# A squared decay by exponential or by product, and the engine of the state copies, in a hybrid encoder layer

## What was changed

For the first two tiles the second exponential of `gex`, exp(2 log a), which ScalarE computed from the tanh, becomes the product a·a on GpSimd, written over the same buffer. In all nine tiles the copy of the scan's last column to the state goes from VectorE to GpSimd. The cost that the scheduler books for each follows from the helper called (`act`: 170 + 0.833 n + 80 per pointer operand; `dve`: 150 + 1.04 n; `pool`: 200 + 2.2 n, in ns).

```diff
@@ gex(c)
                     act(lambda e: e.activation(out=A, in_=E, func=AF.Exp, scale=hcn[:, c:c + 1], bias=hcn[:, c:c + 1]), nt,
                         [("chE", j), ("hcn",)], [("chA", j)], ptr=2, table="exp")
-                    act(lambda e: e.activation(out=E, in_=E, func=AF.Exp, scale=cneg[:, c:c + 1], bias=cneg[:, c:c + 1]), nt,
-                        [("chE", j), ("cneg",)], [("chE", j)], ptr=2, table="exp")
+                    if M == 2:
+                        pool(lambda e: e.tensor_tensor(out=E, in0=A, in1=A, op=ALU.mult), nt, [("chA", j), ("chE", j)], [("chE", j)])
+                    else:
+                        act(lambda e: e.activation(out=E, in_=E, func=AF.Exp, scale=cneg[:, c:c + 1], bias=cneg[:, c:c + 1]), nt,
+                            [("chE", j), ("cneg",)], [("chE", j)], ptr=2, table="exp")
@@ scan(c)
                     dve(lambda e: e.tensor_tensor_scan(out=chI[:, j, 0:np_], data0=chA[:, j, 0:np_], data1=chI[:, j, 0:np_],
                                                        initial=hst[:, c:c + 1], op0=ALU.mult, op1=ALU.add), np_,
                         [("chA", j), ("chI", j), ("hst", c)], [("chI", j)], per=2.2)
-                    dve(lambda e: e.tensor_copy(out=hst[:, c:c + 1], in_=chI[:, j, np_ - 1:np_]), 1, [("chI", j)], [("hst", c)])
+                    pool(lambda e: e.tensor_copy(out=hst[:, c:c + 1], in_=chI[:, j, np_ - 1:np_]), 1, [("chI", j)], [("hst", c)])
```

## What the kernel has to compute

```python
def rglru(x, h0, w_a, b_a, w_x, b_x, lam):
    xh = x.reshape(B, T, N_RNN_HEADS, RNN_HEAD_DIM)
    r = sigmoid(einsum('bthi,hij->bthj', xh, w_a) + b_a)
    i = sigmoid(einsum('bthi,hij->bthj', xh, w_x) + b_x)
    log_a = -8.0 * r * softplus(-lam)
    a = exp(log_a)
    mult = sqrt(-expm1(2.0 * log_a))          # sqrt(1 - a^2)
    u = mult * (i * x)
    h[t] = a[t] * h[t-1] + u[t]               # per channel, along time
    return h, h[:, -1]

def layer(x, ...):
    xn = rmsnorm(x, g_pre_mix)
    xa, ga, u, v, gates = split(xn @ w_in)    # 1024 -> 6144 columns
    hseq, h_last = rglru(causal_conv(xa), h0, ...)
    o_a = (hseq * gelu(ga)) @ w_br_a
    o_b = (gelu(u) * spatial_gate(layernorm(gelu(v)), w_s, b_s)) @ w_br_b
    g_a, g_b = split(sigmoid(gates))
    x = x + rmsnorm((g_a * o_a + g_b * o_b) @ w_out)
    gate, up = split(rmsnorm(x) @ w_ffn_in)   # 1024 -> 2 x 2816
    return x + rmsnorm((silu(gate) * up) @ w_ffn_out)
```

## Baseline

| | |
|---|---|
| time, median of three | 2086.51 us (2083.87 to 2179.25) |
| profiled execution, its own time | 2085.36 us |
| its span, slowest core | 2083.8 us (cores: 2072.5 to 2083.8) |
| TensorE matmul busy | 2051.6 us, 98% |
| VectorE busy | 1194.1 us, 57% |
| ScalarE busy | 920.5 us, 44% |
| GpSimd busy | 359.1 us, 17% |
| chain that ended last | PE 92%, DMA 3%, DVE 2%, ACT 1%, POOL 1% |

### Its profile

How to read it: one execution, slowest core, us unless ns; L and a number is a source line. 1 busy time by engine, 2 the same in 40 slices (tenths; PEclk the granted TensorE clock), 3 DMA queues, 4 the chain that set the end, 5 groups by cost and what they waited for, 6 DMA issues and landing times.

```text
span 2083.8 us, 34649 instructions; the slowest of 8 cores (2072.5 to 2083.8 us)
## 1 busy us (share of the span) xinstructions
PE 2051.6 (98%) x10729; PEld 1016.0 (49%) x10729; DVE 1194.1 (57%) x1887; ACT 920.5 (44%) x1556; POOL 359.1 (17%) x728
## 2 busy tenths in 40 slices
PE   8999999999999999999999999999999999999998
PEld 3444444444444444444454455545565555455554
DVE  4788477624784267843666258624872688345243
ACT  5488467214761256512662157313742484133111
POOL 3211243102311122001210032002200221121000
PEclk9999999999999999999999999999999999999999
DMA  9965669998578874776654475547666746685562
GB/s 203 175 138 104 175 180 216 191 214 248 172 183 188 231 240 132 194 195 206 222 186 159 152 258 187 191 144 231 223 215 203 249 149 203 229 258 183 195 204 81
DMA packets 113670, 401.41 MB, mean 193 GB/s; under 512 B 14089, under 2 KB 14097, under 8 KB 113490
## 3 DMA queue, kind: packets, MB, share of 16 engines
q1 hardware_dynamic: 96786, 340.43, 49.4%
q0 software_dynamic: 16272, 57.68, 17.4%
q10 hardware_dynamic: 432, 1.09, 0.2%
HBM read 403.26 MB, written 53.54 MB: 219 GB/s over the span
## 4 chain that ended last, share of the span: by engine, by line
PE 92%; DMA 3%; DVE 2%; issue 1%; ACT 1%; POOL 1%; ACTq 0%; DVEq 0%; POOLq 0%; SPq 0%
PE ps L788 64%; PE ps L1384 14%; PE ps L1282 5%; PE ps L1078 5%; PE ps L969 1%; DMA wring<-wall 1%; DMA xin<-xp 1%; PE ps L684 1%; PE ps L1397 1%; PE ps L1141 1%; DMA x<-xp 1%; ACT ffT L678 0%; DVE chI L1008 0%; DVE xcf L951 0%; ACT ffT L669 0%
## 5 line engine op out<-in xcount | busy, mean ns | idle before, releaser
L788 PE MATMUL ps<-xnT,wring 128*128 128x512 bf16 (+2 forms) x5696 | 1154.1, 359 | 6.1 <-DVE hst L1011 3.3
L788 PEld LDWEIGHTS ps<-xnT,wring 128*128 128x128 bf16 x5696 | 553.5, 98 | 555.0 <-issue 17.2
L1384 PE MATMUL ps<-wring,ffT 128*128 128x512 bf16 x1364 | 295.9, 379 | 0.0
L1363 ACT ACTIVATE sgt<-ps 128x512 f32<-128x512 f32 (+2 forms) x198 | 109.6, 555 | 390.4 <-PE ps L788 370.2
L1367 DVE SCALAR_TENSOR_TENSOR sgt<-sgt,ps 128x512 f32<-128x512 f32 (+2 forms) x198 | 125.2, 632 | 200.1 <-PE ps L788 194.6
L1384 PEld LDWEIGHTS ps<-wring,ffT 128*128 128x128 bf16 x1364 | 133.4, 98 | 160.7
L951 DVE SCALAR_TENSOR_TENSOR xcf<-xa,vecs_sb,xcf 128x512 f32<-128x512 f32 (+2 forms) x240 | 162.9, 679 | 25.6
L1369 DVE SCALAR_TENSOR_TENSOR ffT<-sgt,ps 128x512 bf16<-128x512 f32 (+2 forms) x198 | 125.9, 636 | 38.9 <-PE ps L788 34.7
L500 POOL DMA_DIRECT2D wring<-wall x113 | 64.4, 572 | 423.6 <-PE ps L788 277.9
L656 POOL TENSOR_SCALAR stats<-stats 128x1 f32<-128x1 f32 (+1 forms) x132 | 37.1, 281 | 534.4 <-ACT ffT L669 440.4
L1407 ACT ACTIVATE sgt<-ps 128x512 f32<-128x512 f32 x66 | 38.6, 593 | 193.8 <-PE ps L1384 182.1
(11 more groups left out here) (165 smaller groups left out, 2088.9 us busy)
## 6 DMA issues: line engine op xcount, KB each, us to landing
wring<-wsc SPq DMA_DIRECT2D x473, 512.0 KB, 4.6
wring<-wall POOLq DMA_DIRECT2D x107, 512.0 KB, 10.8
wsc<-wring SPq DMA_DIRECT2D x68, 512.0 KB, 8.8
x<-xp SPq DMA_DIRECT2D x31, 512.0 KB, 7.7
yp<-x SPq DMA_DIRECT2D x29, 512.0 KB, 7.1
xin<-xp SPq DMA_DIRECT2D x28, 512.0 KB, 6.8
wring<-wsc SPq DMA_DIRECT2D x12, 256.0 KB, 2.8
wring<-wall POOLq DMA_DIRECT2D x6, 256.0 KB, 6.6
```

Source lines behind the costliest of these rows:

```text
L788: mm(lambda e, k=k: e.matmul(ps[:, b, 0:nt], lhsT=wv[:, k, m * 128:(m + 1) * 128], rhs=rhsT[:, k, 0:nt], start=(k == 0), stop=(k == NCH - ...
L1363: act(lambda e: e.activation(out=sgt[:, i, 0:nt], in_=ps[:, b, 0:nt], func=AF.Tanh, scale=0.5), nt, [("ps", b)], [("sgt", i)])
L1384: mm(lambda e, j=j, kk=kk, b=b, PT=PT, col=col: e.matmul(ps[:, b, :], lhsT=ffT[:, j, col:col + 128], rhs=wv[:, kk, :], start=(j == 0), sto ...
```

## Forecast, written ahead of the run

The prediction took TensorE to bound the kernel where the change acts. It put the sum at 3 us won and 1 us lost, from 2086.5 to 2084 us, with a range of 2072 to 2100 us.

## Timing with the edit

The edit hardly moved the run time (-0.37%).

The changed kernel takes 2077.9 us at the median, against 2085.3 us before: a ratio of 0.9963, 95% interval 0.9953 to 0.9973, so 7 to 8 us faster. The sum of the prediction, 3 us won and 1 us lost, had the sign right and a third of the size.

The account below looks back on a forecast made before the run.

Parts of the forecast that it names:

- 3 us won and 1 us lost: Whole kernel: the forecast's sum of gains and losses, taking it from 2086.5 to 2084 us.
- TensorE bounds the kernel here, and what is left to win is small: First two tiles' gate work: TensorE busy 49.55 and 49.65 of 50 us, ScalarE 42.5 and 39.9 us.
- 0.8 us of idle time, 2.9 us in the window behind, and some matmuls that only fill waits: TensorE in the first two tiles' gate windows (0.8 us idle) and the window after (2.9 us); filler matmuls given no size.
- Removing 13 us of ScalarE and 11 us of VectorE takes perhaps 2 us of waits out of the first tiles: First tiles: of 24 us leaving both engines nearly nothing lies on the path, perhaps 2 us of waits.
- A wait of 3.3 us behind the state copy can vanish: The one wait for VectorE's work: it can vanish, winning up to 3.3 us, or become one on GpSimd.
- Products hold up the weight loads on GpSimd, for 1 us: GpSimd's queue: products waiting for exponentials delay weight loads, already queued 4.5 us in all; 1 us lost in the sum.
- The scheduler redoes all later work, which can't be priced; it widens the range: All work after the change: its order is redone by the scheduler; no size given, only a wider range.

## Looking back

### Why the prediction was right in sign and short in size

**The main cause.** The kernel became 7 to 8 us faster because other booked costs made its list scheduler emit the first tiles' work in another order, in which TensorE waits less at two handovers: ahead of the projections that need the last scans, and ahead of the transposes that need ScalarE's scaled rows. The time in which TensorE did nothing useful fell from 5.5 to 2.5 us at the first and from 5.6 to 1.9 us at the second. With the product and the copies moved to GpSimd but the old order of all instructions kept, the kernel took 0.9999 (0.9987 to 1.0010) of the time before. With the new order, and the exponential and the copies left on their old engines, it took 0.9970 (0.9960 to 0.9981), against 0.9963 (0.9953 to 0.9973) for the whole change.

**TensorE bounds the kernel here, and what is left to win is small.** Right. It was 98% busy, and the result is 0.37%.

**To be won: 0.8 us of idle time, 2.9 us in the window behind, and some matmuls that only fill waits.** This is the term that was mis-sized: the fillers were named and not counted. Between 175 and 330 us the kernel before ran 28 of them at 0.22 us, 6 us, and the changed one none. They stood for real waits: with 32 of them taken out of the kernel before, the projections behind them started as late as with them (8.28 against 8.29 us behind the start of the block ahead of the first of them), and TensorE was idle in their place. The busy share showed these waits as work.

**Removing 13 us of ScalarE and 11 us of VectorE takes perhaps 2 us of waits out of the first tiles.** The reason was wrong: in the old order, moving the work alone moved the time by nothing (0.9999). VectorE's operations grew while GpSimd worked: a scan went from 1.28 to 2.03 us beside older work of GpSimd that the product had pushed back, just behind the exponential that had been saved. VectorE's busy time on core 0 stayed at 1194.3 us (1194.7 us before), though 72 copies of 0.154 us had left it. Within the new order the relief is worth about 2 us by the median of the eight cores (2073.7 us without it, 2071.3 us with it, in two series), and one wait for ScalarE is 0.45 us with it and 2.0 us without it; by the slowest core 0.9970 and 0.9963 overlap. So the right sign of the forecast, 3 us won and 1 us lost, is in good part luck: most of the gain is not the one that it named.

**A wait of 3.3 us behind the state copy can vanish.** Cores 0 to 3, which can be compared, never had it: only cores 4 and 7 of the profile before have this wait (3.4 and 3.3 us, at 84 us). At the same block of matmuls core 0 waited 2.6 us and core 3 4.5 us for a weight load, so the copy may not have been the cause on the other two either. As a gain of the whole it should hardly have been counted.

**Products hold up the weight loads on GpSimd, for 1 us.** Not seen. TensorE waited for the cast loads between 60 and 430 us for 0 to 1.4 us in after and 0.4 to 4.5 us before, on the same four cores.

**The scheduler redoes all later work, which can't be priced; it widens the range.** Half right: it was where most of the effect lay, and it was put down as noise around a sum of reliefs. Each half of the change alone gave it nearly in full by the slowest core (product 0.9965, copies 0.9967), by different ways: with the product alone the time without useful work fell only at the first handover (to 1.6 us), with the copies alone at both (to 1.5 and 1.4 us). By the median of the eight cores the product alone won 5 us and the copies alone 9 us. What made the order before worse is shown as far as the two handovers: the last scans of the first two tiles, and the scaled rows ahead of the transposes. Why each booking leads to its order was not followed, and 2.5 us of the gain that arose behind 430 us have no shown cause; the new order alone is not it, as with the old engines in that order the stretch took 1619.7 us, within 1 us of before. Booking the old exponential 160 ns dearer, with nothing moved, also won 5 us by the median of the eight cores (2076.9 against 2081.7 us), with less waiting at the first handover alone; by the slowest core that kernel is unclear (0.9978, 0.9951 to 1.0004).

### What to carry to other kernels

Where a program orders its own instructions by booked costs, any change of an operation is two changes. Split them: keep the old order with the new operations, and the new order with the old ones, before crediting an engine's relief. Count filler matmuls as waiting time, not as TensorE's work, and look up which result they wait for: that is what a change can win when the busy share says 98%.

### What was not expected of the hardware

VectorE slows when GpSimd works on SBUF beside it. Between 60 and 225 us on core 0 the convolution's operations of VectorE took this before and after:

```profile
L951 DVE SCALAR_TENSOR_TENSOR xcf<-xa,vecs_sb,xcf 128x512 f32<-128x512 f32 x42 | 31.6, 751 | 4.5
```

```profile
L951 DVE SCALAR_TENSOR_TENSOR xcf<-xa,vecs_sb,xcf 128x512 f32<-128x512 f32 x42 | 36.0, 857 | 4.5
```

The same 42 operations cost 4.4 us more. It goes with the product and not with the copies: with the product alone the mean was 793 ns, and with the copies alone on GpSimd the row is as before:

```profile
L951 DVE SCALAR_TENSOR_TENSOR xcf<-xa,vecs_sb,xcf 128x512 f32<-128x512 f32 x42 | 31.6, 751 | 4.5
```

With the product alone moved, all of VectorE's work on core 0 rose from 1194.7 to 1204.2 us: 16 products of 1.2 us on GpSimd, with the order that came with them, cost the other engine 9.5 us. In the old order, with product and copies moved, VectorE was busy for 1195.6 us, though 11 us of copies had left it.

The Trainium skill ("SBUF — State Buffer", section "SBUF: two separate sides") says that a VectorE instruction with two inputs in SBUF and a GpSimd instruction that reads SBUF contend for a shared pair of ports, which one of them holds for its whole instruction while the other waits; the longer operations fit that, and no run here shows the lock itself.

A copy of one column pays in the other direction: 0.154 us on VectorE, 0.53 us at the mean on GpSimd in the first 330 us, with single ones at 0.72 us (over all 72, the median is 0.185 us).
